# One late spill, one start signal, four high-part copies and the order of VectorE's first-quarter work moved in a fused decoder layer

### Which function is being tuned?

```python
z = x @ w_in                                   # (544, 8*512 + 4*1024)
a_x, a_gate, b_val, b_gate, c_in, d_b, d_c, d_h, gates = split(z)
a_conv, rg_buf_new = causal_dwconv(rg_buf, a_x, rg_conv_w)         # width 4
y_a = rg_lru(a_conv + rg_conv_b, ...) * gelu(a_gate)
glu = b_val * sigmoid(b_gate)
b_conv, cf_buf_new = causal_dwconv(cf_buf, glu, cf_conv_w)         # width 31
y_b = silu(layer_norm(b_conv + cf_conv_b, cf_ln_g, cf_ln_b))
y_c, pool_buf_new = pool_mixer(pool_buf, c_in, ...)                # windows 2, 4, 8, 16, then a linear map
sc_conv, sc_buf_new = causal_dwconv(sc_buf, d_c * d_h, sc_conv_w)  # width 3
y_d = d_b * sc_conv
merged = sum(sigmoid(gates[n]) * (branches[n] @ w_branch[n]) for n in range(4))
x = layer_norm(ALPHA * x + merged @ w_out, ln1_g, ln1_b)
f = (silu(x @ w_ff_gate) * (x @ w_ff_up)) @ w_ff_down
x = layer_norm(ALPHA * x + f, ln2_g, ln2_b)
```

### What was edited?

Nothing is computed otherwise. The spill of the high part of sum 2 is issued two units earlier. The signal `tails_taken` for chunk 0 comes from a small extra transpose on TensorE, behind waits for `misc_ready` (VectorE) and `tails_out` (ScalarE's copy of `poolT`), instead of a one-column copy on ScalarE. At the first pair, ScalarE runs `gate` ahead of `pack_tails`. `g_high(1)` moves from behind the second `gate` of its pair to ahead of it, and `g_high(2)` further up, ahead of `used(u + 1)`. On VectorE `g_sum(2)` is no longer split around `statistics` but stands whole ahead of it; `branch_norm` 0 and 1 stand ahead of `product(0, 2, 1)`, 2 and 3 ahead of `g_sum(3)`, and `decay_start(0)` ahead of `product(0, 3, 1)`.

```diff
@@ SyncE, units of the quarters @@
+                elif k == 15:
+                    spill(2, 0)
                 elif k == 17:
-                    spill(2, 0)
                     spill(2, 1)
@@ ScalarE, start @@
             act.activation(poolT[:, :, :], aux[:, 3, 0:480].rearrange("p (c n) -> p c n", c=KW), ACT.Copy)\
                .then_inc(tails_out, 1)
-            act.wait_ge(misc_ready, 1)
-            act.wait_ge(tails_out, 1)
-            act.activation(bn_rs[:, 0:1, 0:1], ones[:, 0:1], ACT.Copy).then_inc(tails_taken, 1)
@@ ScalarE, pairs @@
                 u = i * 4 + (U_MIX + 16 * q)
+                gate(u, 0, 0)
                 if tails:
                     pack_tails(KW - 1)
-                gate(u, 0, 0)
                 if jobs:
                     side(4 * (i - 1))
-                if q == 0 and i == 3:
-                    g_high(3)
+                if q == 0 and i >= 2:
+                    g_high(i)
...
                     store_tails(KW - 1)
+                if q == 0 and i == 1:
+                    g_high(1)
...
                 gate(u + 2, 2, 1)
-                if q == 0 and i < 3:
-                    g_high(i)
+                if q == 0 and i == 0:
+                    g_high(0)
@@ TensorE, before the loop over chunks @@
+            pe.wait_ge(misc_ready, 1)
+            pe.wait_ge(tails_out, 1)
+            pe.transpose(aux[:, 1, 0:P], ident[:, :], ident[:, :]).then_inc(tails_taken, 1)
@@ VectorE (g_sum no longer takes a range of its three steps) @@
             ve.wait_ge(yc_split, KW)
-            g_sum(2, 0, 1)
+            g_sum(2)
             statistics(W, b_mean, b_std, b_tmp, bvar_ready)
             ve.wait_ge(spilled[1], 2 * 16)
             product(0, 2, 0)
-            g_sum(2, 1, 3)
+            g_low(2)
             ve.wait_ge(bstd_ready, 1)
             after(link(ve.reciprocal(b_std[:, :], b_std[:, :])))
-            g_low(2)
-            product(0, 2, 1)
             branch_norm(0)
             branch_norm(1)
+            product(0, 2, 1)
+            branch_norm(2)
+            branch_norm(3)
             g_sum(3)
             product(0, 3, 0)
             g_low(3)
-            branch_norm(2)
-            branch_norm(3)
+            decay_start(0)
             product(0, 3, 1)
-            decay_start(0)
```

More of the change, by code:

```diff
@@ L1940, in x_part, with g_sum @@
                 return x_hi[part].bitcast(F32), x_lo[part].bitcast(F32)
-            def g_sum(j, n0=0, n1=3):
-                if j and n0 == 0:
+            def g_sum(j):
+                if j:
                     ve.wait_ge(spilled[(0, 0, 0, 2)[j]], 2 * 16)
@@ L1953, in g_sum @@
                           ((a11h, a21h, ALU.subtract), (t, a11l, ALU.add), (t, a21l, ALU.subtract)))[j]
[L1954 to L1960, removed]
+                for x, y_, op in steps_[:2]:
+                    after(link(ve.tensor_tensor(t, x, y_, op)))
+                x, y_, op = steps_[2]
+                ve.tensor_tensor(t, x, y_, op).then_inc(g_made_ready, 1)
             def g_low(j):
```

### What did one profiled run look like?

How to read it: one execution, slowest core, us unless ns; L and a number is a source line. 1 busy time by engine, 2 the same in 40 slices (tenths; PEclk the granted TensorE clock), 3 DMA queues, 4 the chain that set the end, 5 groups by cost and what they waited for, 6 DMA issues and landing times.

```text
span 939.0 us, 18699 instructions
## 1 busy us (share of the span) xinstructions
PE 922.2 (98%) x7311; PEld 918.6 (98%) x7311; DVE 704.4 (75%) x1032; ACT 415.4 (44%) x659; POOL 325.8 (35%) x260
## 2 busy tenths in 40 slices
PE   8999999999999999999999999999999999999995
PEld 8999999999999999999999999999999999999995
DVE  2799999899896898777777699888887878321125
ACT  4422232326657423545444357555554557222222
POOL 5765665658634453000006443000000004443324
PEclk9999999999999999999999999999999999999998
DMA  8633233322445623332433320443334333422202
GB/s 239 189 91 90 77 98 90 89 68 84 138 147 187 195 70 112 113 99 72 121 101 112 86 74 26 122 122 91 89 91 119 102 89 102 146 85 84 80 1 96
DMA packets 169109, 98.30 MB, mean 105 GB/s; under 512 B 4906, under 2 KB 164946, under 8 KB 169057
## 3 DMA queue, kind: packets, MB, share of 16 engines
q1 hardware_dynamic: 166825, 96.66, 35.4%
q10 hardware_dynamic: 2232, 0.92, 0.4%
HBM read 89.94 MB, written 7.62 MB: 104 GB/s over the span
## 4 chain that ended last, share of the span: by engine, by line
PE 91%; DVE 5%; POOL 2%; issue 1%; ACT 1%; DMA 0%; POOLq 0%; DVEq 0%
PE main L1274 48%; PE main L1426 26%; PE aux L1426 4%; PE aux L1274 4%; PE main L1498 3%; PE main L1688 1%; PE aux L1260 1%; POOL x_lo L720 1%; PE main L1307 1%; PE aux L1498 1%; DVE merged L2150 1%; DVE main L2147 0%; POOL w_lo L634 0%; DVE aux L2182 0%; DVE merged L2195 0%
## 5 line engine op out<-in xcount | busy, mean ns | idle before, releaser
L634 POOL TENSOR_TENSOR w_lo<-raw,w_hi 128x1024 fp32r<-128x1024 f32 (+1 forms) x100 | 231.4, 2318 | 566.6 <-ACT w_hi L757 566.0
L757 ACT ACTIVATE w_hi<-raw 128x1024 fp32r<-128x1024 f32 x128 | 135.1, 1057 | 152.9 <-PE main L1274 118.6
L1274 PE MATMUL main<-x_hi,w_lo 128*128 128x272 f32 x784 | 162.5, 288 | 1.0 <-ACT sig L874 1.0
L1274 PE MATMUL main<-x_hi,w_hi 128*128 128x272 f32 x784 | 162.2, 288 | 0.0
L1274 PE MATMUL main<-x_lo,w_hi 128*128 128x272 f32 x784 | 161.7, 288 | 0.0
L1274 PEld LDWEIGHTS main<-x_hi,w_lo 128*128 128x128 f32 x784 | 123.2, 188 | 1.3 <-ACT sig L874 1.3
L1274 PEld LDWEIGHTS main<-x_lo,w_hi 128*128 128x128 f32 x784 | 123.1, 188 | 0.0
L1274 PEld LDWEIGHTS main<-x_hi,w_hi 128*128 128x128 f32 x784 | 122.4, 189 | 0.0
L1808 DVE SCALAR_TENSOR_TENSOR aux<-glu_pad,miscT,aux 128x512 f32<-128x512 f32 x112 | 75.2, 748 | 0.0
L2135 DVE SCALAR_TENSOR_TENSOR scr<-x_lo,main 128x544 f32<-128x544 f32 x6 | 4.3, 722 | 86.9 <-PE main L1274 86.9
L1274 PE MATMUL main<-y,w_hi 128*128 128x272 f32 x400 | 66.2, 287 | 0.0
(11 more groups left out here) (423 smaller groups left out, 2602.6 us busy)
## 6 DMA issues: line engine op xcount, KB each, us to landing
raw<-in_w_in SPq DMA_DIRECT2D x64, 512.0 KB, 4.2
raw<-in_w_ff_gate SPq DMA_DIRECT2D x22, 512.0 KB, 4.0
raw<-in_w_ff_up SPq DMA_DIRECT2D x22, 512.0 KB, 5.0
raw<-in_w_branch SPq DMA_DIRECT2D x32, 256.0 KB, 3.4
raw<-in_w_ff_down SPq DMA_DIRECT2D x16, 512.0 KB, 3.7
raw<-in_w_out SPq DMA_DIRECT2D x8, 512.0 KB, 3.6
raw<-in_w_ff_down SPq DMA_DIRECT2D x8, 384.0 KB, 3.3
kept_sums<-g_made_hi SPq DMA_DIRECT2D x4, 544.0 KB, 3.8
```

The source lines that it names most:

```text
L634: pool.tensor_tensor(w_lo[s][:, 0:n, :], raw[s][:, 0:n, :], w_hi[s][:, 0:n, :].bitcast(F32), ALU.subtract).then_inc(w_lo_ready, 1)
L757: act.activation(w_hi[s][:, :, :], raw[s][:, :, :], ACT.Copy).then_inc(w_hi_ready, 1)
L1274: mm = pe.matmul(ps[:, h, :], w[s][:, k, :], x[:, h * HALF:(h + 1) * HALF], start=(first and k == 0 and j == 0), stop=(last and k == n - 1 ...
```

### How long did it take before?

| what | before |
|---|---|
| median of 3 runs | 940.89 us |
| the profiled execution's own time | 940.77 us |
| span of the profile | 939.0 us |
| TensorE busy | 922.2 us (98%) |
| VectorE, ScalarE, GpSimd busy | 704.4, 415.4, 325.8 us |
| share of TensorE in the chain that ended last | 91% |
| waits of TensorE between 26 and 500 us, of the list of waits | one, 1.0 us, for ScalarE's sigmoid |
| GpSimd's low-part subtraction beside `g_sum(1)` | from 247.95, 2.70 us |
| `g_sum` operations (VectorE, 128x1088) in other places | 1.27 to 1.29 us each |
| ScalarE around `pack_tails`: last packed copy's end; sigmoid's table load; sigmoid | 218.45; 218.46, 1.28 us; 219.76, 0.62 us |
| ScalarE's Exp ahead of it; a high-part copy; the sigmoid's end at the second gate unit of pair 1 | 215.86, 0.21 us; 1.05 us; 246.93 |

### What did the forecast say?

The prediction took TensorE, busy for 98% of the span, to bound the kernel. Its terms, +1.5 - 0.2 + 0.7 + 1.3 = +3.3 us, gave 944.2 us, with a range of 942.5 to 946.0.

### What happened to the run time?

The kernel now needs 1.0% more time.

The changed kernel took 950.38 us, the median of six runs (949.37 to 952.87), against 941.02 us for the kernel before over the six runs of both measurements: a ratio of 1.0103 with a 95% interval of 1.009 to 1.0115. That is 9.4 us slower where 3.3 was forecast. Of the four high-part copies only those of sums 1 and 2 moved; `g_high(0)` and `g_high(3)` stand where they stood.

A forecast was written before the change was run, and what follows sets the result against it.

The forecast's parts named there:

- The bound: Whole kernel: TensorE is busy for 98% of the span, so a new wait on it is paid in full.
- the other way that the prediction weighed: Slack at the start and in ScalarE's queue takes up three new waits, the 1.0 us wait goes: 939.9 us; faster: 0.04.
- The start: Before unit 2, the new transpose waits for ScalarE's poolT copy, ending at 27.60; this costs 1.5 us.
- The first pair: The 1.02 us sigmoid wait goes, but packed rows come at about 219.8 instead of 218.45; about 0.2 us gain is left.
- The sigmoid of pair 1: g_high(1) ahead of the second gate waits for g_sum(1); the bank frees at about 251.4, wanted at 250.76: 0.7 us.
- The read ahead of the side product: Pair 2: two more g_sum(2) operations ahead of statistics make side(4) wait 0.5 us, or 1.9 with GpSimd's slowing; 1.3 taken.
- The order of branch_norm and decay_start touches nothing TensorE waits for: VectorE's reordering of branch_norm and decay_start, like the earlier spill, was claimed to touch no TensorE wait; no cost was added.
- The rival: Theory put up before the experiments: early g_high(1) holds back ScalarE and packs GpSimd's subtractions onto VectorE's work; no chance given.

### Why was the prediction wrong in size, though right in direction?

The main cause of the measured 9.4 us is VectorE's new order in the first quarter, above all the whole of the sum `g_sum(2)` ahead of `statistics`. `statistics` must read a PSUM bank pair before TensorE may overwrite it with a small side product. That read came 7.2 us later (at 268.1 instead of 260.9), TensorE sat idle for 4.2 us, and its granted clock then fell to about 0.8 on average over 9 us; the stretch behind the wait took 1.85 us more, most of it by the clock. With VectorE's order put back (and the high-part copy of sum 2 on ScalarE with it) and all the rest of the change kept, the kernel took 943.6 us instead of 950.4. Moving this sum alone in the kernel before (with its high-part copy on ScalarE) cost 5.8 us: 4.0 us of waiting and 1.8 us behind it, most of it by the clock.

Point by point:

- **The bound was read rightly.** The prediction held that TensorE is busy for 98% and pays each new wait in full. All four new waits went to the end: the shift of 8.47 us at 303 us is that of the end (8.5 us). So the other way that the prediction weighed, that slack takes up the new waits and only the old wait goes away, fell.
- **The start: 1.5 us forecast, 1.8 measured.** The new transpose waits for ScalarE's `poolT` copy, and TensorE's unit 2 starts at 28.05 instead of 26.25. The signal and the transpose, put at 0.15 us, took 0.47: from the copy's end at 27.58 to 28.05.
- **The first pair: a gain of 0.2 us forecast, 0.3 measured.** The 1.02 us wait for the sigmoid went away, and a wait of 0.72 us for the packed rows came; the second gate unit starts 1.5 us late, where unit 2 started 1.8 us late.
- **The sigmoid of pair 1: 0.7 us forecast, 0.9 measured.** The copy of sum 1 ahead of the gate makes TensorE wait 0.67 us, and behind the wait it is 2.41 us late instead of 1.48. The rest is the restart: behind the same wait in the kernel with VectorE's order put back, the 48 products of the gate unit took 6.30 us instead of 6.01. The forecast that sum 1's last operation would be short once GpSimd's subtraction came later was right: 1.29 us instead of 3.37.
- **The read ahead of the side product: 1.3 us forecast, 4.2 measured. This step failed.** It allowed 2.6 us for two more operations, took off about 1.4 us because TensorE was late already and the sum would start a little earlier, and put GpSimd's hold-up at about 1.4 us at the most, of which it took 0.8. In the run the middle operation took 3.36 us instead of 1.29, which is 2.07 us. The split of y ahead of it did start earlier relative to TensorE, but it took 5.81 us instead of 3.73, because two of GpSimd's subtractions now ran back to back beside it, and so VectorE reached the sum 2.6 us late where TensorE was 2.4 us late: nothing came of the 1.4 us. From these, 2.6 + 2.1 + 2.6 - 2.4 less the slack of 0.74 us gives 4.2 us. In the old order the two reads ran beside GpSimd's subtraction, which did not hold them up (0.72 us each), and two of the three sums ran when it was over.
- **The hold-up's size, by experiment.** With sum 2 alone moved, halving the one subtraction of GpSimd beside it cut the operation from 3.37 to 2.26 us and the wait from 4.0 to 2.9 us.
- **The clock: not in the sum at all, most of 1.85 us measured. This term was left out.** Behind the 4.2 us wait TensorE ran at a mean granted clock of 0.76 and then 0.83. Where the clock stayed at 1.00, behind the wait of 2.9 us with the halved subtraction, the twelve products of the side work still took 1.74 us instead of 1.50, so 0.24 us of the 1.85 are the restart and about 1.6 the clock. The prediction priced a wait as its own length. The Trainium skill's page "TensorE: Matmul & The Clock Gate", section "HAM oscillation — how this bites in real kernels", tells of TensorE starting cold behind waits in a loop. This trace agrees that the clock falls behind a wait, here a single one, with those two stretches, but not at once: the first 1.1 us behind the wait still had 1.00.
- **"The order of branch_norm and decay_start touches nothing TensorE waits for".** True in the changed kernel's trace, where TensorE was already 8.5 us late behind this wait. It does not hold in general: with sum 2 alone put back in the changed kernel, the low part of sum 2 ahead of the reciprocal and `branch_norm` ahead of the product made TensorE wait 1.1 us for a product, and a late copy another 1.6 us for ScalarE's side work; the kernel took 946.8 us, and 943.6 only with the whole order put back.
- **The rival, that the early copy of sum 1 is the main cause, fell.** With only that copy put back, the y split was short again (3.73 us), yet the wait stayed at 4.0 us and the kernel took 949.2 us.

The terms of the profiled execution are 1.8 - 0.3 + 0.9 + 4.2 + 1.85 = 8.5 us. The median lies 0.9 us higher. The executions of the changed kernel scatter from 949.4 to 952.9 us, where VectorE's old order gives 943.2 to 943.8; and behind waits of the same 4.0 us the stretch that followed took 1.8 us more in one kernel's profile and 3.0 us in another's. Of eight executions of the changed kernel, three had a mean granted clock of 0.995 and took 949.2 to 949.4 us, and five had 0.993 and took 950.3 to 952.9. So the rest is likely the clock again. It is not shown, since no trace tells where a slower execution lost its time and the five spread over 2.6 us at the same mean clock.

### What carries over to other kernels?

Before moving a sum up in an in-order queue, look for the reads of PSUM banks behind it: what frees a bank for TensorE goes first, and what only feeds a later stage can fill the time behind it. Price each moved VectorE operation as it runs beside GpSimd at its new place, not as it runs alone, for both operations ahead of the wait and those that it moves. And add a clock term when the new wait of a fully busy TensorE is some microseconds long. When you undo a part of such a change, undo an order as a whole, since a wait that goes away can uncover the next one.

### What did the runs show of the hardware?

- **GpSimd and VectorE in turn.** A VectorE sum of 128x1088 with both inputs in SBUF takes 1.29 us alone. When it starts beside GpSimd's subtraction it ends 1.14 to 1.15 us behind GpSimd's end, whatever is left of that: at 251.79 behind 250.65 before the change, 265.36 behind 264.21 after it, 264.55 behind 263.40 with the copy of sum 1 put back, and 262.19 behind 261.04 with the halved subtraction. This is a block for the rest of the operation, not a sharing. The reads from PSUM ahead of the side product took 0.71 and 0.72 us everywhere, before the change beside the subtraction of 258.46 to 261.62. The Trainium skill's page "SBUF — State Buffer", section "SBUF: two separate sides", calls the port pair of the two engines an exclusive lock that also covers VectorE operations with two SBUF inputs against a GpSimd operation that reads SBUF; the four ends above agree. Its "starts first" agrees too, in the other direction: the row of each of these subtractions starts while the sum ahead still runs, and it ends a fixed time behind that sum's end, at 250.65 behind 248.39, 264.21 behind 261.97, 263.40 behind 261.13 (2.24 to 2.27 us), and the halved one at 261.04 behind 259.90 (1.14 us). So their rows of 2.70, 3.33 and 3.16 us, against 2.39 us for a subtraction that ran beside no sum, are a wait for the sum that started first, and then the work.
- **The clock behind a wait.** Behind waits of 4.0 to 4.2 us the granted clock fell in each of the four profiles that had one: to 0.76 and then 0.83 in the changed kernel, 0.64 and 0.88 with sum 2 alone, 0.50 and 0.80 with the copy of sum 1 put back, 0.50 and 0.98 with the start signal put back. The twelve and 48 matmuls behind it cost 1.8, 1.8, 3.0 and 1.8 us more than before, of which some 0.24 us are the restart. Behind the wait of 2.9 us it stayed at 1.00 in the one profile taken, but the mean clock of the five executions was 0.997 in three and 0.994 in two.
